# The pairs' modulation chunks as VectorE dot products, with the context values moved behind the transposes

**Profiler page.** How to read it: one execution, slowest core, us unless ns; L and a number is a source line. 1 busy time by engine, 2 the same in 40 slices (tenths; PEclk the granted TensorE clock), 3 DMA queues, 4 the chain that set the end, 5 groups by cost and what they waited for, 6 DMA issues and landing times.

```text
span 2017.7 us, 35600 instructions
## 1 busy us (share of the span) xinstructions
PE 1824.0 (90%) x15054; PEld 1495.8 (74%) x15054; DVE 1086.5 (54%) x1820; ACT 755.8 (37%) x1270; POOL 72.7 (4%) x131
## 2 busy tenths in 40 slices
PE   6999977777676789999999899999999999999998
PEld 4788644434443479888988788897688898987888
DVE  0233311101110278788667878764778866777773
ACT  2111200000000247644545554444554454755443
POOL 0200000000000000100000010000010000000000
PEclk8999989988988999999999999999999999999999
DMA  9457799999999975854674475476284577334533
GB/s 406 181 224 318 308 428 427 429 428 430 428 429 428 426 308 204 326 227 186 271 298 175 193 276 200 144 301 276 105 342 181 182 280 314 136 112 167 190 140 131
DMA packets 42185, 552.40 MB, mean 274 GB/s; under 512 B 6496, under 2 KB 6880, under 8 KB 7008
## 3 DMA queue, kind: packets, MB, share of 16 engines
q1 hardware_dynamic: 33408, 454.22, 56.5%
q0 software_dynamic: 8672, 96.67, 11.6%
HBM read 549.63 MB, written 1.05 MB: 273 GB/s over the span
## 4 chain that ended last, share of the span: by engine, by line
PE 68%; DMA 23%; DVE 6%; ACT 2%; issue 1%; SPq 0%; DVEq 0%; ACTq 0%
PE bank L578 24%; PE bank L583 16%; DMA ada_ring<-in_moe_side 14%; PE bank L584 8%; DMA ring<-in_moe 4%; PE bank L563 3%; PE bank L641 2%; PE bank L572 2%; PE bank L858 2%; PE bank L617 1%; DMA ring<-in_v 1%; DMA ada_ring<-in_ada_last 1%; PE bank L1145 1%; PE bank L998 1%; PE bank L1013 1%
## 5 line engine op out<-in xcount | busy, mean ns | idle before, releaser
L584 PE MATMUL bank<-h_parts,ring_parts 128*128 128x256 f32 x1408 | 396.2, 281 | 0.0
L584 PEld LDWEIGHTS bank<-h_parts,ring_parts 128*128 128x128 f32 x1408 | 266.7, 189 | 0.0
L583 PE MATMUL bank<-h_parts,mixT_parts 128*128 128x512 f32 x704 | 250.7, 399 | 0.0
L1290 ACT CAST mixT_parts<-ring 128x1024 fp32r<-128x1024 f32 (+1 forms) x152 | 152.3, 1004 | 205.5 <-PE bank L584 118.0
L583 PE MATMUL bank<-h_parts,xn_parts 128*128 128x512 f32 x640 | 227.9, 399 | 0.0
L2037 DVE TENSOR_TENSOR mixT<-mixT,bank 128x128 f32<-128x128 f32 x32 | 9.2, 287 | 339.9 <-ACT mixT L1431 339.9
L583 PEld LDWEIGHTS bank<-h_parts,mixT_parts 128*128 128x128 f32 x704 | 132.3, 188 | 33.0
L1290 ACT CAST xn_parts<-ring 128x1024 fp32r<-128x1024 f32 x96 | 100.2, 1052 | 143.3 <-PE bank L584 127.8
L583 PEld LDWEIGHTS bank<-h_parts,xn_parts 128*128 128x128 f32 x640 | 120.3, 188 | 30.0
L578 PE MATMUL bank<-work_parts,mixT_parts 128*128 128x256 f32 x448 | 126.3, 282 | 0.0
L2375 DVE TENSOR_TENSOR ring_parts<-ring,mixT_parts 128x1024 fp32r<-128x1024 f32 x88 | 107.6, 1224 | 30.3 <-ACT mixT_parts L1290 30.3
(11 more groups left out here) (358 smaller groups left out, 4173.2 us busy)
## 6 DMA issues: line engine op xcount, KB each, us to landing
ring<-in_moe SPq DMA_DIRECT2D x48, 2048.0 KB, 27.2
ada_ring<-in_moe_side SPq DMA_DIRECT2D x48, 2048.0 KB, 25.9
ada_ring<-in_ada POOLq DMA_DIRECT2D x45, 2048.0 KB, 13.8
ring<-in_gu SPq DMA_DIRECT2D x44, 2048.0 KB, 8.0
ring<-in_down SPq DMA_DIRECT2D x32, 1408.0 KB, 6.2
ring<-in_na SPq DMA_DIRECT2D x12, 2048.0 KB, 10.3
ring<-in_qk SPq DMA_DIRECT2D x12, 2048.0 KB, 9.1
ring<-in_out SPq DMA_DIRECT2D x10, 2048.0 KB, 8.6
```

The source lines that it names most:

```text
L583: mm(dst[:, :], w[0], h_parts[:, 0:3:2, k, :], start=start, stop=False)
L584: return mm(dst[:, 0:T], w[1], h_parts[:, 0, k, :], start=False, stop=stop)
L1290: return nc.scalar.copy(o, i)
```

**Starting point.**

| what | before |
|---|---|
| median of 3 executions | 2016.22 us (2015.13 to 2018.52) |
| the profiled execution, its time | 2019.49 us |
| its span in the trace | 2017.7 us |
| TensorE busy in the span | 1824.0 us (90%) |
| VectorE busy in the span | 1086.5 us (54%) |
| 104 to 121 us (projections of the second pair): TensorE, VectorE busy | 17.00 and 5.75 of 17.00 us |
| 121 to 132 us (transposes to scores): TensorE, VectorE busy | 11.00 and 3.38 of 11.00 us |
| a VectorE TENSOR_TENSOR of 128x1024 f32 from SBUF (L2375), mean | 1219 ns |

**Computes.**

```python
sc = jax.nn.silu(c)                                  # c: (1, 1024)
mod_x = sc @ w_ada[li] + b_ada[li]                   # w_ada: (1024, 6144)
sh1, sc1, g1, sh2, sc2, g2 = jnp.split(mod_x[:, None, :], 6, axis=-1)
ux = (rms_norm(x, norm1) * (1 + sc1) + sh1) @ w_in   # x: 256 latent tokens
uc = (rms_norm(xc, norm1) * (1 + csc1) + csh1) @ w_in  # xc: 256 context tokens
attn_x = na_latent(qx * scale, kx, vx, kc, vc, rpb)  # 8 heads of 64
x = x + g1 * mix_out(fx, attn_x, conv_x, w_fourier, w_out)
hx2 = rms_norm(x, norm2) * (1 + sc2) + sh2           # then the experts
```

**Modification.** For the pairs' eight modulation chunks the weights are laid out transposed: each partition holds four rows of 1024 weights, one for each of its output channels. A row of the conditioning is spread over all partitions once, by a product with ones. VectorE multiplies each weight row with it and sums, 8 times a pair, 3 of them between the maximum and the reciprocal, 3 behind the normalisation, 2 behind the copies of the transposed probabilities. TensorE's two modulation products of each pair go away, and the values of the context tokens are computed behind the transposes.

```diff
+        c_spread = probT.rearrange("p h n -> p (h n)")[:, 0:D]
+        c_row = flat(ada_rows)
 ...
+            pe.wait_ge(na["row_ready"], 1)
+            for c in range(2):
+                m = mm(bank[6 + c][:, :], cst("ones"), c_spread[:, 512 * c:512 * (c + 1)], start=True, stop=True)
+            m.then_inc(na["row_done"], 1)
 ...
-                    if not first:
-                        pe.wait_ge(na["ada_ready"], j)
                     project(bank[2][:, 0:T], w, P, hcT).then_inc(na["qk_proj"], 1)
 ...
                     rows(v4[:, 0:2, :], w, 2 * P, P, hT)
-                    rows(v4[:, 2:4, :], w, 2 * P, P, hcT).then_inc(used[n0 % RING], 1)
                 if last:
-                    pe.wait_ge(na["ada_ready"], NA_PAIRS)
 ...
                     m.then_inc(na["t_done"], 1)
                 if not last:
-
-                    pe.wait_ge(na["qk_ready"], j + 1)
-                    ada(n0 + 1, bank[2][:, 0:T], r)
-                    ada(n0 + 2, bank[0][:, 0:T], r)
+                    rows(v4[:, 2:4, :], w, 2 * P, P, hcT).then_inc(used[n0 % RING], 1)
 ...
                 if not last:
-                    pe.wait_ge(na["ada_row"], j + 1)
-                    ada_columns(bank[2][:, 0:4], ada_rows[:, 0, :], 1)
-                    ada_columns(bank[2][:, 4:8], ada_rows[:, 1, :], 1).then_inc(na["ada_done"], 1)
+                    pe.wait_ge(na["qk_ready"], j + 1)
 ...
+            V.tensor_tensor(c_spread.rearrange("p (k n) -> p k n", k=KT), cst("ident").unsqueeze(1).broadcast_to([P, KT, P]),
+                            c_wide[:, :, 0:1].broadcast_to([P, KT, P]), ALU.mult).then_inc(na["row_ready"], 1)
 ...
+            dve.wait_ge(na["row_done"], 1)
+            for c in range(2):
+                V.tensor_copy(c_row[:, 512 * c:512 * (c + 1)], bank[6 + c][:, :])
 ...
+            def ada_dots(j, q0, q1):
+
+                for q in range(q0, q1):
+                    n = FIRST["na"] + 1 + q // 4
+                    w = slot(n).rearrange("p (q n) -> p q n", q=4)[:, q % 4, :]
+                    if q % 4 == 0:
+                        wait_chunk(dve, n, j)
+                    m = V.tensor_tensor_reduce(w, w, c_row, 1.0, 0.0, ALU.mult, ALU.add, stat[:, 4 + q // 4, q % 4:q % 4 + 1])
+                    if q % 4 == 3:
+                        m.then_inc(used[n % RING], 1)
+
 ...
+                if not last:
+                    ada_dots(j, 0, 3)
+                if not first:
                     dve.wait_ge(na["e_ready"], j)
 ...
                     m.then_inc(na["p_ready"], 1)
+                if not last:
+                    ada_dots(j, 3, 6)
+                if not first:
                     dve.wait_ge(na["t_done"], j)
 ...
                 if not last:
-
-                    wait_used(dve, FIRST["na"] + 1, j)
-                    V.tensor_copy(ada_rows[:, 0, :], bank[2][:, 0:T])
-                    wait_used(dve, FIRST["na"] + 2, j)
-                    V.tensor_copy(ada_rows[:, 1, :], bank[0][:, 0:T]).then_inc(na["ada_row"], 1)
-
+                    ada_dots(j, 6, 8)
 ...
-                    dve.wait_ge(na["ada_done"], j + 1)
-                    V.tensor_tensor(mod[:, bass.ds(2 * KT + 8 * j, 8)], bank[2][:, 0:8],
+                    wait_used(dve, FIRST["na"] + 2, j)
+                    V.tensor_tensor(mod[:, bass.ds(2 * KT + 8 * j, 8)], stat[:, 4:6, :].rearrange("p a n -> p (a n)"),
                                     vec[:, bass.ds(VEC["b_ada"][0] + 2 * KT + 8 * j, 8)], ALU.add).then_inc(na["ada_ready"], 1)
```

More of the change, by code:

```diff
@@ L241, in build @@
             "qk_proj", "qk_ready", "v_ready", "scores", "s_ready", "mx", "m_ready", "e_ready", "rs", "p_ready",
-            "t_done", "pt_act", "pt_dve", "o_done", "o_ready", "ada_row", "ada_done", "ada_ready")}
+            "t_done", "pt_act", "pt_dve", "o_done", "o_ready", "row_ready", "row_done", "ada_ready")}
         sk = {n: sem("sb_" + n) for n in (
@@ L1842, in normalise_in @@
                     V.tensor_tensor(xn[:, k, :], src[:, k, :], rinv2[e], ALU.mult).then_inc(xn_ready, 1)
+            dve.wait_ge(silu_done, 1)
+            dve.wait_ge(const_loaded, 16)
+            V.tensor_tensor(c_spread.rearrange("p (k n) -> p k n", k=KT), cst("ident").unsqueeze(1).broadcast_to([P, KT, P]),
+                            c_wide[:, :, 0:1].broadcast_to([P, KT, P]), ALU.mult).then_inc(na["row_ready"], 1)
             for n in range(N_HEAD):
@@ L2546, in lay_out @@
         na += [np.concatenate([pair, np.zeros((P, SLOT - pair.shape[1]), np.float32)], 1)]
-        na += [x.reshape(P, -1) for x in ada[N_HEAD + 2 * j:N_HEAD + 2 * j + 2]]
+        for n in range(N_HEAD + 2 * j, N_HEAD + 2 * j + 2):
+            na += [f["w_ada"][0][:, 512 * n:512 * n + 512].reshape(D, 4, P).transpose(2, 1, 0).reshape(P, -1)]
     o["na"] = np.stack(na)
```

**Forecast.** It took the later-released weight loads, no longer hidden by TensorE's work, to bound the pairs. Terms 0.4 - 0.8 + 1.75 = +1.3 us, plus about 1 us queueing, passed on by the expert stage; predicted 2018.5 us, range 2014 to 2027.

**Effect.** The edit cost 0.54% of the run time.

The kernel became slower: 2028.68 us (2026.76 to 2030.77) beside 2018.52 us for the kernel before, measured side by side with it in 7 runs each; the ratio is 1.0054, with a 95% interval of 1.0042 to 1.0065, so 8.5 to 13 us.

A forecast was written before the change was run, and what follows sets the result against it.

The forecast's parts named there:

- the 18 us taken off TensorE: Four attention pairs: modulation products of 4.57 us a pair leave TensorE, but later weight release keeps the gain from the end.
- loads queued behind would slow the one waited for, by 1 us in all: Pairs' weight loads: later chunks, already released, queue right behind the first and cost about another 1 us in all.
- 34.2 forecast from the rows of before: The four weight loads: first pair's wait 7.91 us stays, next chunks' loads 8.0 us, output weights' load 10.26 us.
- The way to a slower end that the prediction named: Weight loads: three issued at once share bandwidth, the waited-for one takes about 10.3 us, not 8; about 2027 us; slower 0.34.
- The price of a wait: Steady pairs: TensorE waits 4.2 us for the next chunk against 4.57 us removed, so two pairs gain about 0.4 us each.
- counted as exposed before and unchanged: First pair's wait (7.91 us) stays; output weights' load (10.26 us) was exposed too, its release comes 1.75 us later.
- The start: Ahead of the pairs: spreading the conditioning row costs about 0.4 us.
- -0.8 + 1.75: Attention pairs and output projection: two steady pairs gain about 0.4 us each; output weights' release comes 1.75 us later.
- another 1 us for queueing: Pairs' loads: later chunks queue right behind the first, expected to cost another 1 us in all.
- passed the delay on as forecast: Expert stage behind the attention: starts later by the summed delay and passes it on.
- VectorE's cost: Pairs: eight 128x1024 products, some 1.2 us each, near 10 us a pair, fit VectorE's idle time; probabilities ready before transposes.

**Why the prediction was wrong.**

**The main cause.** The change lost about 10 us because TensorE now stands still for 4.0 to 6.8 us ahead of the second, third and fourth pairs' projections and of the output projection, where it had idled 1.6 us at most, and the chip lowers its granted clock over such a wait: the projections behind it took 13.00, 13.52 and 12.07 us instead of 10.6, and the output projection 15.21 instead of 12.32, together 9.7 us. With products of constants filling the waits, everything else unchanged, they took 10.63 and 12.32 us again at a granted clock of 1.00, and the kernel took 2019.24 us instead of 2028.68. With VectorE's products cut to nearly nothing it still took 2028.45 us.

**That the 18 us taken off TensorE would not reach the end: right.** The prediction read from the chain of waits that 10.1 us of work had hidden the load of the next pair's weights, and that after the change only the values and the scores, 3.8 us, would follow the release. The trace shows it: 3.8 us of work, then 4.0 us idle until the load that began at 123.38 us landed 7.56 us later. In the nine microseconds before that release the data queues had moved 2 GB/s; the load was late, not slow.

**That loads queued behind would slow the one waited for, by 1 us in all: not seen.** The four loads took 8.46, 7.56, 7.60 and 10.13 us, 33.75 in all, against 34.2 forecast from the rows of before; only the first, ahead of the second pair, took longer than the one before (7.91 us). The way to a slower end that the prediction named, 2.3 us more for each load and 2027 us, hit nearly the right time by luck, through a mechanism that did not happen.

**The price of a wait: the step that failed.** The prediction priced a wait at its own length: "TensorE waits 8.0 - 3.8 = 4.2 us in every pair. Two steady pairs thus gain about 0.4 us each." The pair did not shrink from 27.9 to 27.5 us, it grew to 29.7 and 30.2 us, since its projections grew by 2.4 and 3.0 us. The waits ahead of the second pair and of the output projection were counted as exposed before and unchanged. Their loads did stay in the chain, but TensorE had done its modulation products meanwhile and idled only 1.6 and 0.3 us; now it idles 6.8 and 6.5 us there, and the work behind these two waits took 2.4 and 2.9 us longer, more than half of the loss. Nothing in the sum held what TensorE does after it has stood still, although the trace of the kernel before held it: its first projection, behind a wait of 1.5 us and other short ones, took 10.01 us at a granted clock of 0.74. The Trainium skill describes this case, in "TensorE: Matmul & The Clock Gate", section "HAM oscillation — how this bites in real kernels": waits for loads between bursts of matmuls set the clock back, and every burst starts slow. The traces agree, with 0.78 to 0.88 granted over the projections behind the waits and 1.00 where the wait was filled.

**The start: mis-signed.** Spreading the conditioning row was to cost 0.4 us. Its two products fill the wait for the first modulated tile, the granted clock there is 1.00 instead of 0.74, and the first projection takes 7.15 us instead of 10.01, so that the pairs began 2.8 us earlier. The two products alone, put into the kernel before, gave the same 7.16 us, but no difference in the whole time that could be measured (ratio 0.9995, 0.9983 to 1.0008).

**The sum, put right.** In the traces the load that the next layer begins with, queued behind all weights of the experts, lands 9.2 us later (704.7 instead of 695.5 us), and the whole span is longer by as much. Of that, 9.7 us are the slow projections behind the waits, 1.0 us the routing products (5.10 instead of 4.09 us, a loss that the kernel before also shows when the two head products are put into it, and that was not there with the waits filled, with the context values put back or with VectorE's products cut short: 4.09 us), and -2.9 us the faster first projection. What is left, 9.2 - 9.7 - 1.0 + 2.9 = 1.4 us, is the waits and the moved work themselves, for which the prediction had -0.8 + 1.75, about 1 us, and another 1 us for queueing. The expert stage passed the delay on as forecast: it is bound by its loads, 428 GB/s in both traces with the DMA engines busy all the time.

**VectorE's cost: right.** One product of 128x1024 took 1.22 us, as the row of another two-operand pass of that size (1219 ns) had it, and the probabilities were ready before the transposes. "VectorE: DVE Perf Modes" of the Trainium skill, section "The TRN2 errata — SBUF-src ops pay a fixed extra latency per instruction", has a formula for another two-operand operation, a `tensor_tensor` add of fp32, that gives an estimate of (1024 + 151) / 0.96 = 1224 ns for this size. The trace agrees, with 1222 ns for VectorE's product with its sum.

**What the order was worth.** With the context values put back ahead of the transposes and the modulation left on VectorE, a pair took 25.6 us instead of 30.2, and the kernel 2019.34 us (ratio to before 1.0008, 0.9997 to 1.0019). So the move cost most of the time, and VectorE's products none of it that was seen. Only behind the wait ahead of the second pair, which the modulation products no longer fill, the projections stayed slow (13.39 us). Why that version did not end below the kernel before, although its output projection began 4.2 us earlier, stays open: its trace shows the lead lost in the stage of the first experts, which nothing in it touches, at a granted clock of 0.56.

**What to carry to other kernels.**

Work that is taken off a busy engine pays only as far as nothing behind it was hidden by that work: before moving it, look in the chain of waits for what runs between the release of a buffer and the next use, and compare it with the time from issue to landing. Look too at what the engine does inside a wait that is in the chain already: taking that work away gains nothing, and here it left TensorE idle. Price a new wait of TensorE by the wait and by the work behind it at the lower clock; here 4.0 us of waiting cost another 1.5 to 3.0 us. Where a wait can't be removed, products that compute nothing can be worth their place: 43 of them, all inside waits, made the changed kernel 9 us faster.

**What the runs showed that was not expected.**

The price of a wait did not grow with it: 6.8, 4.0 and 4.0 us of idle TensorE were followed by projections that took 2.4, 3.0 and 1.5 us longer. Shorter idle stretches left it alone in the steady pairs: with 1.1 and 1.4 us idle in a pair, in the version with the context values put back, the projections took 10.63 us, and behind 3.2 us of idle TensorE its output projection took 12.32 us. Yet behind 1.5 us of idle TensorE the first projection of the kernel before ran at 0.74, so the length of the idle stretch alone does not decide it.

Three loads of 2 MB queued together, issued within 1.5 us of each other, did not delay the first of them in the steady pairs: it landed after 7.56 and 7.60 us, against 8.0 us in the kernel before, where the next load was issued 3.6 us later.

The clock in the routing and first expert products differed between traces of kernels that are the same there: the gather of the first experts took 3.73 us in the kernel before and in the changed one, 7.03 us with the context values put back, and 7.04 us with VectorE's products cut to 8 elements. In the last two and in the kernel before TensorE had idled the same 2.3 us just ahead of that stage.
